# The order of conv parts and state transposes between the projection groups of a hybrid attention and convolution layer

### What is the reference?

```python
q, k, v, u = mixer_inputs(h, norm_mix, w_in)      # u = a * sigmoid(b): value times gate
attn = swa(q, k, v, attn_sinks)                   # window 128, sinks, softmax
u_hist = concat(state, u)                         # 30 rows of history (zeros for the prompt)
conv = silu(layernorm(depthwise(u_hist, w_dw) + b_dw))
h = h + concat(attn, conv) @ w_out
h = h + relu(rms_norm(h) @ w_up)**2 @ w_down
new_conv = u_hist[:, -30:]                        # the states that are returned
```

### Which lines change?

The list gets another order inside each chunk, and `pe_states` is split into two calls that stand in the list. `h` is half an attention step.

```diff
                 MID.append(("g", c, tg))
                 half()
                 if tg == 2 and c > 0:
-                    MID.append(("c", c - 1, 1))
+                    MID.append(("c", c - 1, 0))
                     half()
                 MID.append(("v", c, tg))
                 half()
-                if tg == 1 and c > 0:
-                    MID.append(("c", c - 1, 0))
-                    half()
-                if tg == 2 and c > 0:
-                    MID.append(("c", c - 1, 2))
-                    half()
-                    half()
+            if c > 0:
+                MID.append(("c", c - 1, 1))
+                half()
+                MID.append(("c", c - 1, 2))
+                if c == 7:
+                    MID.append(("s", 0, 0))
+                half()
+                if c == 7:
+                    MID.append(("s", 1, 0))
+                half()
...
-        def pe_states(e):
+        def pe_states(e, prompt):
             e.wait_ge(s_u, 24)
-            e.wait_ge(s_y, 21)
+            if prompt:
+                e.wait_ge(s_y, 21)
+            n, c0 = (32, 0) if prompt else (128, 32)
             for half_ in range(2):
                 for j in range(4):
-                    ins = e.transpose(PB[half_][:, j * 128:(j + 1) * 128], uf[:, half_ * 4 + j, 32:160], identf[:])
-                ins.then_inc(s_uot, 1)
-            for half_ in range(2):
-                for j in range(4):
-                    ins = e.transpose(PB[2 + half_][0:32, j * 128:(j + 1) * 128], uf[:, half_ * 4 + j, 0:32], identf[:])
+                    ins = e.transpose(PB[2 * prompt + half_][0:n, j * 128:(j + 1) * 128],
+                                      uf[:, half_ * 4 + j, c0:c0 + n], identf[:])
                 ins.then_inc(s_uot, 1)
...
+                elif what == "s":
+                    pe_states(e, c)
-            pe_states(e)
```

### What does the profiler show before the change?

How to read it: one execution, slowest core, us unless ns; L and a number is a source line. 1 busy time by engine, 2 the same in 40 slices (tenths; PEclk the granted TensorE clock), 3 DMA queues, 4 the chain that set the end, 5 groups by cost and what they waited for, 6 DMA issues and landing times.

```text
span 1550.3 us, 24688 instructions; the slowest of 8 cores (1545.5 to 1550.3 us)
## 1 busy us (share of the span) xinstructions
PE 1493.5 (96%) x9180; PEld 791.1 (51%) x9180; DVE 551.6 (36%) x1126; ACT 324.4 (21%) x749; POOL 61.9 (4%) x70
## 2 busy tenths in 40 slices
PE   6999989898999899999999999999999999999997
PEld 2544555555444466644456654446664445665443
DVE  3622677676474722211222222112222112222117
ACT  3732222221444521100011110001110001111222
POOL 1010000000000000000000000000000000000000
PEclk9999999998999999999999999999999999999999
DMA  9986464654944247546543464346534553465336
GB/s 209 201 128 72 79 104 91 111 99 101 307 84 75 37 68 137 95 74 132 83 68 55 65 87 67 55 61 83 76 55 58 85 75 55 57 86 76 55 55 244
DMA packets 113844, 147.50 MB, mean 95 GB/s; under 512 B 4289, under 2 KB 94145, under 8 KB 111841
## 3 DMA queue, kind: packets, MB, share of 16 engines
q0 software_dynamic: 94544, 93.95, 42.8%
q1 hardware_dynamic: 19186, 51.98, 11.1%
HBM read 215.61 MB, written 15.99 MB: 149 GB/s over the span
## 4 chain that ended last, share of the span: by engine, by line
PE 90%; DMA 3%; SPq 2%; DVE 2%; issue 1%; ACT 1%; DVEq 0%; POOL 0%; ACTq 0%; POOLq 0%
PE pb L589 32%; PE pb L606 32%; PE pb L572 7%; PE pb L382 6%; PE pb L409 3%; PE pb L421 3%; SPq L1253 2%; PE pb L447 2%; DMA W<-w_in 2%; DMA MT<-UT 1%; PE sc L465 1%; PE pb L361 1%; PE sc L361 0%; DMA xs<-xin 0%; PE pb L549 0%
## 5 line engine op out<-in xcount | busy, mean ns | idle before, releaser
L589 PE MATMUL pb<-xT,W 128*128 128x384 bf16 x3072 | 500.2, 326 | 0.2 <-issue 0.2
L606 PE MATMUL pb<-W,AT 128*128 128x512 bf16 x2304 | 497.9, 379 | 0.0
L589 PEld LDWEIGHTS pb<-xT,W 128*128 128x128 bf16 x3072 | 300.4, 98 | 198.9 <-issue 0.4
L606 PEld LDWEIGHTS pb<-W,AT 128*128 128x128 bf16 x2304 | 225.4, 98 | 271.4
L828 ACT ACTIVATE rtmp<-pb 128x384 f32<-128x384 f32 x192 | 94.3, 491 | 774.6 <-PE pb L589 774.6
L1170 DVE TENSOR_TENSOR AT<-rtmp 128x384 bf16<-128x384 f32 x192 | 107.2, 558 | 391.1 <-ACT rtmp L828 391.1
L1181 DVE TENSOR_TENSOR h<-h,pb 128x512 f32<-128x512 f32 x144 | 99.0, 687 | 377.5 <-PE pb L606 377.5
L382 PE MATMUL pb<-W,xT 128*128 128x512 bf16 x448 | 106.9, 394 | 4.5 <-DMA W<-w_in 4.5
L738 ACT ACTIVATE Pb<-sc,negm 128x128 bf16<-128x128 f32 (+1 forms) x144 | 42.9, 380 | 144.3 <-DVE negm L999 140.5
L382 PEld LDWEIGHTS pb<-W,xT 128*128 128x128 bf16 x448 | 43.9, 101 | 55.9 <-issue 12.6
L409 PE MATMUL pb<-xT,W 128*128 128x384 bf16 (+1 forms) x384 | 70.0, 337 | 0.9 <-ACT QT L713 0.9
(11 more groups left out here) (143 smaller groups left out, 778.8 us busy)
## 6 DMA issues: line engine op xcount, KB each, us to landing
W<-w_up POOLq DMA_DIRECT2D x16, 2048.0 KB, 18.8
W<-w_down POOLq DMA_DIRECT2D x16, 2048.0 KB, 17.0
MT<-UT SPq DMA_DIRECT2D x128, 104.0 KB, 2.4
xs<-xin SPq DMA_DIRECT2D x10, 1024.0 KB, 9.1
W<-w_in POOLq DMA_DIRECT2D x8, 1024.0 KB, 18.0
W<-w_out POOLq DMA_DIRECT2D x4, 2048.0 KB, 16.9
y<-h SPq DMA_DIRECT2D x8, 1024.0 KB, 4.5
h<-xin SPq DMA_DIRECT2D x3, 2304.0 KB, 15.3
```

The source lines that it names most:

```text
L589: ins = e.matmul(PB[n % 4][:, 0:384], W[tile % 2][:, kc, fc * 128:(fc + 1) * 128], xT2[:, kc, tg * 384:(tg + 1) * 384], start=(kc == 0), s ...
L606: ins = e.matmul(PB[6 + k][:], AT[:, c, (b - 1) * 128:b * 128], W[tile % 2][:, c, :], start=(c == 0), stop=(c == 15))
```

### How fast was the old version?

| | |
|---|---|
| time, median of 3 runs | 1553.28 us |
| the profiled execution's own time, and its span | 1551.8 us, 1550.3 us |
| TensorE matmuls busy | 1493.5 us, 96% of the span |
| VectorE, ScalarE, GpSimd busy | 551.6, 324.4, 61.9 us |
| mean granted TensorE clock of the cores | 0.986 to 0.990 |
| gate groups (L409), value groups (L421) | 70.0 us, 68.3 us |
| conv parts of chunks 0 to 6 (L447) | 32.4 us |
| share of TensorE in the chain that ended last | 90% |

### What was expected?

Up to about 396 us TensorE was taken to bound the kernel, losing time to waits; 5.5 us won against 4.6 us lost made it about 1 us faster, 1552.3 us, range 1548.8 to 1556.4 us.

### What happened to the run time?

Run time stayed within half a per cent, down by 0.32%.

The kernel with the change takes 1549.91 us, the median of 21 runs, against 1553.66 us for the kernel before in the same series. The ratio to before is 0.9968, with a 95% interval of 0.9952 to 0.9983; timed a second time it was 0.9971 (0.9961 to 0.9982). That is 3 to 5 us faster. In one series of one experiment (the new order of the conv parts alone, first series) two to six of the eight cores had a lower mean clock in every execution (0.97; in the one traced, 0.81 for about 160 us from the output projection on), so its time is that of these cores and its second series is the one to read.

The account below looks back on a forecast made before the run.

Parts of the forecast that it names:

- 4.6 us lost: Sum of losses: six chunks times 0.7 us from the wait behind the second conv part, plus 0.4 us in the last chunk.
- the stretch before the last chunk's conv: Before the last chunk's conv: it already waits 1.64 us for copies started behind the last conv part, so nothing gained.
- The waits for the window copies: In two chunks TensorE waited 6.3 us for these copies; with five groups in between, about 5.5 us should go.
- A new wait of about 0.9 us in each of six chunks: Third conv part waits for VectorE's eviction of the second: VectorE needs 3.95 us, TensorE has 3.1 us of work.
- the waits for the QT copies: Waits of about 1 us a chunk for the QT copy shrink by some 0.2 us, leaving 0.7 us lost a chunk.
- the way to the slower side: Copies still land late, only 3 us won; new wait 1.3 us a chunk delays scores: 1557 us. Slower by over 0.2%: 0.16.
- The state transposes gain nothing: Transposes fill idle time before the last chunk's conv, but it turns into more of its wait for copies: nothing gained.

### Why the prediction had the direction right and the size too small

The prediction summed 5.5 us won and 4.6 us lost to a kernel about 1 us faster, 1552.3 us. Measured were 1549.91 us against 1553.66 us before, 3 to 5 us faster by the ratios and medians.

The main cause is that five groups of matmuls instead of four now stand between the last conv part of one chunk and the first conv part of the next. This takes away nearly all of TensorE's wait for the window copies and the slow matmuls behind it: the fifth chunk went from 32.5 to 28.1 us, mean of the eight cores. With the first conv part of each chunk put back by one group, and nothing else, the fifth chunk took 31.4 us and the kernel 1552.27 us, 0.9997 of before; with the conv order changed and the state transposes left where they were it took 1548.83 us, 0.9973. The state transposes moved alone gave 1554.7 us, 1.0019.

Two steps of the prediction failed. It priced the wait for the copies by the time that TensorE stood still, and it held the stretch before the last chunk's conv to be fixed. Term by term:

- *The waits for the window copies, 6.3 us in two chunks on the slowest core, mostly go: about 5.5 us won.* The mechanism is right: 1.2 us and 0 us were left in two profiles of the change. The term was sized too small. It took the time that TensorE stood still and left out what follows. In the kernel before, timeline of the fifth chunk:

```profile
279.35 2.86 PE L447 MATMUL pb<-MT,diag 128*32 128x512 bf16 x32 [4.08 <-DMA MT<-UT]
282.14 1.03 PE L465 MATMUL sc<-KT,QT 64*128 64x256 bf16 x4
283.10 3.20 PE L409 MATMUL pb<-xT,W 128*128 128x416 bf16 x16
```

  The conv part takes 2.86 us instead of 1.91 us, the scores 1.03 instead of 0.61: the granted clock was 0.57 between 280 and 284 us, and 0.50 between 281 and 283 us. Over the eight cores the fifth chunk waited 3.1 us on average, but was 4.7 us longer than an ordinary chunk (32.5 against 27.8). In the second profile of the change it takes 28.0 to 28.1 us on every core, 4.5 us less than the mean before. The Trainium skill, "TensorE: Matmul & The Clock Gate", section "What's actually happening", says that the clock has two rates, 1.2 and 2.4 GHz, chosen by how busy the array has been; the trace agrees here, with 0.50 granted behind such a wait (the 0.81 named under the result is neither rate).

  Only the third and the fifth chunk waited, and their copies had been issued beside a weight load; the other chunks' copies had none within 10 us, save the last chunk's. In the kernel before (GpSimd's issue of the load, SyncE's of the copies that the fifth chunk reads):

```profile
259.45 2.30 POOL L1197 DMA_DIRECT2D W<-w_in  x2 [13.42 <-PE pb L421]
259.95 13.56 SPq L1253 DMA_DIRECT2D MT<-UT  x16
```

  and in the change, second profile:

```profile
258.45 2.30 POOL L1200 DMA_DIRECT2D W<-w_in  x2 [9.47 <-PE pb L424]
262.42 11.64 SPq L1256 DMA_DIRECT2D MT<-UT  x16
```

  The new order gives that load a lead of 4.0 us instead of 0.5 us, which the prediction did not see. What the lead does in the fifth chunk is not settled: where TensorE waited for the copies, the first conv part began 18.5 us behind the last one of the chunk before it in the kernel before, 17.6 us with that part put back by one group and 19.0 us in the first profile of the change (means of the cores; the last two have the longer lead). What the fifth group does is plain: without a wait 18.0 us lie between the two parts with it, against 15.3 us before and 14.6 us with the part put back, and in that kernel, with the longer lead alone, the fifth chunk still waited 2.9 us.

- *A new wait of about 0.9 us in each of six chunks behind the second conv part, and the waits for the QT copies (VectorE's copies of the transposed attention outputs) shrink by 0.2 us: 0.7 us a chunk.* The new wait was 0.91 us in an ordinary chunk, as computed, and not the 1.3 us of the way to the slower side. But the QT wait shrank from 0.76 to 0.25 us there, so an ordinary chunk lost 0.3 us (27.8 to 28.1), not 0.7. The estimate moved the VectorE queue by the new wait and forgot that TensorE, having waited already, arrives later at the next wait. The early chunks lost more. In the second chunk the maximum step has a mask to add (L983) and a QT copy is eight small ones (1.20 us instead of 0.28). The third conv part waited 2.3 us there and the chunk took 1.5 us longer, although its waits together rose only from 2.4 to 2.7 us, mean of the cores. In its wake the granted clock fell to 0.50, so that the third chunk's first gate group took 4.80 us against 2.76 us for the next one. That ate most of what the third chunk had won by its copies; it ended 0.4 to 0.6 us shorter. Timeline of the change, first profile:

```profile
197.49 0.69 DVE L983 TENSOR_TENSOR sc<-sc,masks 128x512 f32<-128x512 f32 x1
...
201.29 0.67 PE L450 MATMUL pb<-MT,diag 128*32 128x128 bf16 x32 [2.27 <-DVE yT L967]
...
204.65 4.80 PE L412 MATMUL pb<-xT,W 128*128 128x384 bf16 x16
...
213.12 2.76 PE L412 MATMUL pb<-xT,W 128*128 128x384 bf16 x16
```

- *The state transposes gain nothing: what is filled turns into more of the wait for the last copies.* Right. With the transposes moved alone, the wait of the last chunk's conv grew from 1.7 to 2.6 us on the mean of the cores, and it began 19.3 us behind the last conv part, as it had at 19.4 us. With the conv order changed it is 18.0 us with the transposes moved and 18.1 us without.

- A term was missing: that same stretch was taken as fixed, but went from 19.4 us to about 18.0 us in each of the kernels that have the second and third conv part behind the last value group, also with the first part put back by one group (17.9 us), and not with the transposes alone (19.3 us). The copies start behind the third conv part, and a weight load, the last one before them, behind the value group. In the new order the conv part comes later behind that group, so the weight load has a longer lead. Timeline of the kernel before, the queue of SyncE and GpSimd's issue of the load:

```profile
376.24 11.44 SPq L1253 DMA_DIRECT2D MT<-UT  x16
...
375.53 0.88 POOL L1202 DMA_DIRECT2D W<-w_out  x1 [40.07 <-PE pb L421]
```

  and of the change, second profile:

```profile
373.55 10.58 SPq L1256 DMA_DIRECT2D MT<-UT  x16
...
370.49 0.88 POOL L1205 DMA_DIRECT2D W<-w_out  x1 [37.21 <-PE pb L424]
```

  The lead went from 0.7 to 3.1 us on every core. These two rows are of single cores; on the mean of the eight the 16 copies were issued in 10.8 us instead of 11.0 us, and the conv began 7.1 us instead of 8.3 us behind the last issue, so most of the gain is in the landing. On the core shown before, a copy of this group landed 7.2 to 8.6 us after its issue, where the median of all 128 is 2.4 us. That the two transfers share the DMA engines is the likely reason; it was not tried by itself, and in the fifth chunk a longer lead gave no such clear gain. The Trainium skill, "DMA: Bandwidth & Descriptors", section "Queues, rings and completion order", says that a DMA engine takes turns between its queues; no run here shows the turns themselves, only the shorter time.

Added up over the second profile, mean of the cores, from the second chunk to the last and the stretch behind it: 1.5 - 0.4 + 0.3 - 4.5 + 0.3 + 0.3 + 0.4 - 1.4 = -3.5 us, where the prediction had about -1 us. The third and the fifth chunk had stood 2.4 and 4.7 us above an ordinary chunk, so about 7.1 us were won by the copies instead of 5.5, and 1.4 us more before the last chunk's conv. Set against this, about 5.1 us were lost. That the loss came out near the forecast 4.6 us was luck: four ordinary chunks lost 1.2 us instead of 2.8, the second and third 3.5 us instead of 1.4.

### What carries over to other kernels?

A wait of TensorE for a transfer is to be priced with the slow matmuls behind it, here 4.7 us for 3.1 us of waiting, and so a group of matmuls moved into the gap can be worth more than the wait. Where two parts share one bank and stand close together, the eviction between them waits behind all that VectorE has queued; add up that queue, and follow the next waits too, since a wait taken early makes the later ones shorter. Filling idle time in front of something that waits for a transfer anyway moved the wait here and gained nothing.

### What did the runs show of the hardware that was not expected?

A wait of 2.27 us, with one of about 0.6 us close behind it, was followed by a granted clock of 0.50 (1.2 GHz), and one gate group of 16 matmuls then took 4.80 us instead of 2.76 us. A wait of 0.91 us in the ordinary chunks, with 0.25 us behind it, left the clock at 1.00.
